# Eighteen weight remainders per layer move from GpSimd to VectorE

## The edit

All 30 remainders of a layer's mixer weights are made by VectorE, in the order in which TensorE uses them, and GpSimd's helper with its eighteen calls is dropped. On VectorE, `rest_first` makes four pieces instead of two (dadg, vqi, qk); the six pieces of the ab, ac and ah weights follow those of guv; the first half of the output weights is done in one call of four pieces ahead of the mixers' own remainders; the four of the second half stand behind the logits. TensorE waits on one semaphore where it waited on two.

```diff
@@ TensorE
-                        pe.wait_ge(w1_pool, 6 * l + 2 * i + 2)
-                        pe.wait_ge(w1_lo, 6 * l + 2 * i + 2)
+                        pe.wait_ge(w1_lo, 12 * l + 4 * i + 4)
...
-                pe.wait_ge(in_lo, 6 * l + 4)
+                pe.wait_ge(in_lo, 18 * l + 4)
...
-                pe.wait_ge(ab_lo, 6 * l + 6)
+                pe.wait_ge(in_lo, 18 * l + 10)
...
-                pe.wait_ge(out_lo, 6 * l + 2)
-                pe.wait_ge(in_lo, 6 * l + 6)
+                pe.wait_ge(in_lo, 18 * l + 14)
...
-                pe.wait_ge(out_lo, 6 * l + 6)
+                pe.wait_ge(in_lo, 18 * l + 18)
@@ VectorE
-                    for n in (2, 3):
+                    for n in range(4):
                         at = slice(n * 1024, (n + 1) * 1024)
                         dve.wait_ge(w1_hi, 12 * l + n0 + n + 1)
                         dve.tensor_tensor(w_l[:, s, at], m[:, s, at], f32(high[:, at]), ALU.subtract).then_inc(w1_lo, 1)
...
                 rest_in(6, (w_l[:, 3, :], m[:, 3, :]), w_l[:, 2, :], range(4))
+                rest_in(0, (fw_l[:, 0, :], blocks_w[:, 0, :]), fw_l[:, 1, :], (4, 5))
+                rest_in(2, (fw_l[:, 0, :], blocks_w[:, 0, :]), fw_l[:, 1, :], range(4))
                 taps(range(11, TAPS_FIRST))
...
-                rest_in(12, (w_l[:, 0, :], m[:, 0, :]), w_l[:, 2, :], (2, 3))
+                rest_in(10, (w_l[:, 0, :], m[:, 0, :]), w_l[:, 2, :], range(4))
...
+                rest_in(14, (w_l[:, 1, :], m[:, 1, :]), w_l[:, 3, :], range(4))
                 rest_of_mix(3, 3)
@@ GpSimd
-                rest_of(w1_hi, 12 * l, w_l[:, 2, :], m[:, 2, :], dadg_h, range(2), w1_pool)
-                rest_of(w1_hi, 12 * l + 4, w_l[:, 0, :], m[:, 0, :], vqi_h, range(2), w1_pool)
...
-                rest_of(w1_hi, 12 * l + 8, w_l[:, 1, :], m[:, 1, :], dadg_h, range(2), w1_pool)
-                rest_of(in_hi, IN_SUBS * l, fw_l[:, 0, :], blocks_w[:, 0, :], fw_l[:, 1, :], range(4, 6), ab_lo)
-                rest_of(in_hi, IN_SUBS * l + 2, fw_l[:, 0, :], blocks_w[:, 0, :], fw_l[:, 1, :], range(4), ab_lo)
...
-                rest_of(in_hi, IN_SUBS * l + 10, w_l[:, 0, :], m[:, 0, :], w_l[:, 2, :], range(2), out_lo)
...
-                rest_of(in_hi, IN_SUBS * l + 14, w_l[:, 1, :], m[:, 1, :], w_l[:, 3, :], (0,), out_lo)
...
-                rest_of(in_hi, IN_SUBS * l + 15, w_l[:, 1, :], m[:, 1, :], w_l[:, 3, :], (1, 2, 3), out_lo)
```

More of the change, by code:

```diff
@@ L460, in build @@
         in_hi, in_lo, h1_rounded, h1_ready = sem("in_hi"), sem("in_lo"), sem("h1_rounded"), sem("h1_ready")
-        w1_hi, w1_lo, w1_pool, ab_lo, out_lo = sem("w1_hi"), sem("w1_lo"), sem("w1_pool"), sem("ab_lo"), sem("out_lo")
+        w1_hi, w1_lo = sem("w1_hi"), sem("w1_lo")
         mix_rounded, mix_ready = sem("mix_rounded"), sem("mix_ready")
```

## What the kernel has to compute

```python
def hybrid_layer(x, ...):
    h = rmsnorm(x, g_mix)
    z = h @ w_in
    (a_b, a_c, a_h, g_u, g_v, q, k, v, q_idx, k_idx, w_idx, d_a, d_g) = jnp.split(z, cuts, axis=-1)
    y_a = short_conv_mixer(a_b, a_c, a_h, w_conv_a)
    y_b = gmlp_mixer(g_u, g_v, gmlp_ln_g, gmlp_ln_b, w_s, b_s)
    y_c = dsa_mixer(q, k, v, q_idx, k_idx, w_idx)      # indexer, top-k of 64, sparse attention
    y_d = conformer_conv_mixer(d_a, d_g, w_conf, b_conf, conf_ln_g, conf_ln_b)   # 31 taps
    x = x + jnp.concatenate([y_a, y_b, y_c, y_d], axis=-1) @ w_out
    hf = rmsnorm(x, g_ffn)
    return x + (jax.nn.silu(hf @ w_gate) * (hf @ w_up)) @ w_down
```

## Where the time went without the edit

| | us |
|---|---|
| time before, median of 3 runs (1367.84 to 1369.71) | 1369.15 |
| span of the profiled execution | 1367.6 |
| TensorE busy | 1209.1 |
| VectorE busy | 958.6 |
| ScalarE busy | 717.0 |
| GpSimd busy | 233.0 |
| first layer, start of da's first matmul in the trace | 30.25 |
| first layer, start of the output projection's first matmul | 142.6 |
| first layer, start of the feed-forward's first matmul | 180.7 |
| second layer, the same three | 389.0, 501.1, 539.2 |
| GpSimd's 18 remainders of the first layer, all | 47.6 |

### One profiled run, no edit

One profiled execution on the slowest core, in us unless ns is written; L12 is line 12 of the kernel. 1 busy time (PEld: TensorE's weight loads), 2 busy tenths in 40 slices (PEclk: granted clock), 3 DMA queues, 4 the chain that ended last, 5 costly groups with the idle time before them and its releaser, 6 DMA issues.

```text
span 1367.6 us, 19000 instructions
## 1 busy us (share of the span) xinstructions
PE 1209.1 (88%) x6784; PEld 1008.1 (74%) x6784; DVE 958.6 (70%) x1435; ACT 717.0 (52%) x995; POOL 233.0 (17%) x183
## 2 busy tenths in 40 slices
PE   4876979999885867999999799998669999999996
PEld 4656779999784756999994249567558888888885
DVE  5799565555469975655548884446689888898887
ACT  4332544444343234544426564452457888887885
POOL 4625000000137230000004350025510000000000
PEclk9987899999978969999999889999679999999999
DMA  9214014555903040455579740110517877778774
GB/s 383 104 62 185 0 62 185 184 188 184 367 24 123 15 171 1 154 187 185 187 310 391 301 171 1 62 62 1 245 46 279 327 279 299 307 281 324 277 283 155
DMA packets 21380, 251.40 MB, mean 184 GB/s; under 512 B 2886, under 2 KB 3014, under 8 KB 4682
## 3 DMA queue, kind: packets, MB, share of 16 engines
q1 hardware_dynamic: 21324, 250.68, 47.4%
HBM read 249.62 MB, written 1.05 MB: 183 GB/s over the span
## 4 chain that ended last, share of the span: by engine, by line
PE 72%; DVE 15%; issue 8%; ACT 2%; DMA 1%; POOL 1%; DVEq 0%; SPq 0%; POOLq 0%; ACTq 0%
PE bank L642 21%; PE bank L644 20%; PE bank L643 20%; PE bank L633 3%; PE bank L1130 2%; PE bank L1147 2%; DVE scratch L1695 2%; DMA m<-in_w_in 1%; DVE w_l L1655 1%; DVE h_l L1661 1%; DVE w_l L1922 1%; DVE w_l L2102 1%; PE bank L993 1%; DVE scratch L1749 1%; DVE scratch L1744 1%
## 5 line engine op out<-in xcount | busy, mean ns | idle before, releaser
L2102 DVE TENSOR_TENSOR w_l<-m,w_h 128x1024 fp32r<-128x1024 f32 x196 | 238.9, 1250 | 20.6 <-ACT w_h L1537 19.9
L644 PE MATMUL bank<-h_h,fw_l 128*128 128x256 f32 x800 | 224.2, 280 | 0.0
L642 PE MATMUL bank<-h_h,fw_h 128*128 128x256 f32 x704 | 199.4, 283 | 8.5 <-DVE h_l L1866 8.5
L1537 ACT ACTIVATE w_h<-m 128x1024 fp32r<-128x1024 f32 x200 | 198.0, 1051 | 15.8 <-DMA m<-in_experts 15.7
L643 PE MATMUL bank<-h_l,fw_h 128*128 128x256 f32 x704 | 197.6, 281 | 0.0
L1854 DVE TENSOR_TENSOR fw_l<-blocks_w,fw_h 128x1024 fp32r<-128x1024 f32 x132 | 153.5, 1218 | 0.0
L644 PEld LDWEIGHTS bank<-h_h,fw_l 128*128 128x128 f32 x800 | 152.0, 190 | 0.0
L642 PEld LDWEIGHTS bank<-h_h,fw_h 128*128 128x128 f32 x704 | 133.2, 189 | 10.7 <-issue 9.0
L1878 DVE TENSOR_TENSOR acts<-acts,bank 128x256 f32<-128x256 f32 x44 | 18.5, 420 | 173.6 <-ACT acts L1362 173.6
L643 PEld LDWEIGHTS bank<-h_l,fw_h 128*128 128x128 f32 x704 | 133.8, 190 | 1.8
L1362 ACT ACTIVATE acts<-bank 128x256 f32<-128x256 f32 x44 | 16.9, 384 | 222.8 <-PE bank L644 222.8
(11 more groups left out here) (382 smaller groups left out, 2907.0 us busy)
## 6 DMA issues: line engine op xcount, KB each, us to landing
m<-in_experts SPq DMA_DIRECT2D x50, 2048.0 KB, 7.3
blocks_w<-in_ffn SPq DMA_DIRECT2D x22, 2048.0 KB, 7.4
m<-in_w_in SPq DMA_DIRECT2D x11, 2048.0 KB, 14.0
blocks_w<-in_ffn SPq DMA_DIRECT2D x22, 1024.0 KB, 4.9
m<-in_w_ada SPq DMA_DIRECT2D x8, 2048.0 KB, 12.0
m<-in_w_out SPq DMA_DIRECT2D x6, 2048.0 KB, 7.1
blocks_w<-in_w_ada SPq DMA_DIRECT2D x4, 2048.0 KB, 9.0
blocks_w<-in_w_in SPq DMA_DIRECT2D x2, 2048.0 KB, 18.7
```

The source lines that it names most:

```text
L642: pe.matmul(out_, xh, wh, start=first and i == 0, stop=False, skip_group_check=True)
L644: ins = pe.matmul(out_, xl, wh, start=False, stop=last and i == n - 1, skip_group_check=True)
L1537: act.activation(w_h[:, c % 3, at], m[:, c % 4, at], ACT.Copy).then_inc(hi_ready, 1)
L2102: dve.tensor_tensor(w_l[:, c % 4, at], m[:, c % 4, at], f32(w_h[:, c % 3, at]), ALU.subtract).then_inc(lo_ready, 1)
```

## Measured

The kernel now needs 3.2% less time.

The kernel after the change takes 1326.01 us (median of 4 runs, 1324.88 to 1326.53) against 1369.43 us before (4 runs, 1367.84 to 1370.98): a ratio of 0.968, 95% interval 0.9666 to 0.9694, 43.4 us less. The profiled executions give the same step, 1367.6 to 1323.8 us.

A forecast was written before the change was run, and what follows sets the result against it. The prediction took VectorE's instruction list, slowed by GpSimd, to bound the mixers. Per layer, 6.8 us and 28.5 us of stretches saved, less 11.7 us of added remainders, net about 23; both layers 44 to 46, giving 1325 us, range 1314 to 1341.

The forecast's parts named there:

- first projection starts earlier: Up to TensorE's first projection: two own, two stretched and four stretched activation remainders become eight at full speed, about 6.8 us earlier.
- first taps not stretched: Between first projection and output projection: the first convolution taps lose their stretch beside GpSimd, 8.3 us a layer.
- first rotation not stretched: Between first projection and output projection: VectorE's first rotation loses its stretch beside GpSimd, 6.5 us a layer.
- top-k's taps not stretched: At top-k, before the output projection: the stretch beside GpSimd's subtractions goes, 5.5 us a layer.
- short convolution not stretched: Short convolution before the output projection: the stretch beside GpSimd's last subtractions goes, 6 us a layer.
- ten remainders added, less the qk pair's stretch of 2.2: VectorE's path gains two qk, six abac/ah, two output-weight remainders, 11.7 us; the remainder pair's 2.2 us stretch goes.
- GpSimd's rotation of q and k still holds VectorE: In the mixers: GpSimd's query/key rotation stays and costs VectorE some 6 us, before as after.
- whole layer, to the start of the feed-forward: Net gain of one layer's mixers: about 23 us, perhaps 1 less by a new wait; the feed-forward doesn't change.
- The two that the forecast named: TensorE's chief waits in the first layer's mixers: 7.0 us for the last activation remainder, 6.6 us for a weight remainder.
- the other side: Rival: stretches are VectorE's own, ten remainders before top-k add 11.7 us a layer, about 1392 us; slower given 0.03.
- VectorE finishes roughly one instruction for each of GpSimd's: In the mixers, while GpSimd runs, VectorE crawls: two taps take 4.67 us beside a GpSimd pair, 0.86 us alone.
- Both layers have the same shape: The second layer was taken to gain as the first, about 23 us each, 44 to 46 us for both.

## Afterwards

### Why the prediction was right, and what the runs showed of each step

The main cause: VectorE bounds the mixers, and an elementwise instruction of GpSimd that reads tensors from SBUF holds up VectorE's instructions beside it. With all the new work kept on VectorE and only GpSimd's eighteen instructions per layer put back, as products that nobody waits for, the kernel took 1398.6 us instead of 1326.0. That is 72.6 us for 36 instructions, 2.0 us each. Against the kernel before, where GpSimd was about as busy, the same run was 27 us slower: that is what the 36 added remainders cost on VectorE. The two together, by their ratios 71 less 27, give the 44 us gained. With eight fills in the place of each product, which write and read nothing, the kernel took 1328.6 us. Each third of the change undone alone cost time as well: 1344.5 us with six remainders of the output weights back on GpSimd, 1333.8 with those of ab, ac and ah, 1342.1 with the six early ones.

The forecast was 1325 us, and 1326.01 was measured. Step by step, for the first layer:

| step, us | forecast | measured |
|---|---|---|
| first projection starts earlier | 6.8 | 6.9 (7.5 in the traces, less the 0.7 that they differ by from the start) |
| first taps not stretched | 8.3 | 8.6 (11.78 to 3.20) |
| first rotation not stretched | 6.5 | 6.5 |
| top-k's taps not stretched | 5.5 | 5.5 |
| short convolution not stretched | 6 | 6.3 (8.56 to 2.29) |
| ten remainders added, less the qk pair's stretch of 2.2 | 9.5 | 9.4 |
| GpSimd's rotation of q and k still holds VectorE | 6 | 5.9 (17.4 for 11.6) |
| whole layer, to the start of the feed-forward | 23 | 24.2 (24.9 less 0.7) |

- That VectorE and not TensorE bounds the mixers held: the lead grew from 7.5 us at the first projection to 25.5 us at the output projection, and TensorE's waits for VectorE in the first layer fell from 42.8 to 21.4 us. The two that the forecast named, 7.0 and 6.6 us, are gone; two that it left out, 7.0 and 6.0 us, were as much of the matter and fell to 0.7 and to nothing. The waits that are left are for VectorE but for 0.5 us, the longest 9.9 us for the last tap.
- The 6.8 us up to the first projection were ascribed to instructions at full speed alone. These give 5.1 of the 6.9 us: two remainders and four of the activations took 5.00 + 7.23 us, four and four take 4.63 + 2.49. The rest is order: VectorE used to wait 2.10 us for the third rounded piece, as GpSimd had the first two, and now starts with the first.
- That the stretches were GpSimd's doing and not VectorE's own was what the forecast hung on; the other side was given as 1392 us. The products show it: two taps 0.87 us without GpSimd, 4.61 us beside two products. Over the whole span, the same 1471 instructions kept VectorE busy 999.7 us beside the products and 925.3 beside the fills.
- The rotation that stays did collide with the moved remainders, as the forecast counted: four and six remainders took 7.26 and 10.19 us. GpSimd pays too, 14.8 us for the rotation where the kernel before had 9.2; no wait for it shows.
- "VectorE finishes roughly one instruction for each of GpSimd's" held, and more exactly than it was put: beside each of GpSimd's subtractions one VectorE instruction is stretched and ends just behind it. Of the four short-convolution steps that took 5.83 us, two took 2.56 beside a subtraction each (which ended at 131.60 and 134.08 us, the steps at 131.88 and 134.36), and the other two, behind the last subtraction, 0.47. Where GpSimd pauses, short ones get through at full speed: two first taps took 0.47 each between subtractions that ended at 49.95 us and began at 50.80. What the count doesn't hold is the length. With 2.4 us for each stretched instruction, the run with products was expected at 1388 us and took 1398.6: the long ones, four 128x1024 remainders back to back, took 3.4 us each, close to the 2.34 of a product and the 1.16 of a remainder one after the other. The forecast's own sum did not suffer, since its terms were taken from rows.
- "Both layers have the same shape" missed in the first term. The second layer's first projection came 5.3 us earlier and not 6.8 (lead 24.6 us at the end of the first feed-forward, 29.9 at the projection). Only 2.3 of it lie at the remainders that the forecast counted. 3.0 were won ahead of them, mostly by a term that it didn't have: the two scalings of x took 5.62 us beside GpSimd's first pair and take 1.42 now. To the start of its feed-forward the second layer won 21.4 us, the first 24.2, where the forecast had about 23 for each. That the forecast of the time came out so close is in part luck: the two misses lie on opposite sides.
- Between the output projection and the feed-forward the lead fell, from 25.5 to 24.9 us and from 47.1 to 46.0, which the forecast didn't have. TensorE begins the output projection at its lower clock, and the kernel after stays there longer: 5.2 us for 3.9 in the first layer, 6.1 for 3.9 in the second. Half of these extra 1.3 and 2.2 us is what the lead lost.
- The lead of 46.0 us at the second feed-forward shrank to 43.8 at the end, in code that the change doesn't touch. Single profiles can't tell 2.2 us there from the spread of the runs (1.7 to 3.1 us), and no run was made for it: its cause stays open.

The Trainium skill, page "SBUF — State Buffer", section "Who interferes with whom", says that a VectorE instruction with two SBUF inputs contends with a GpSimd instruction that reads SBUF and not with one that only writes it. The runs agree on both counts: four remainders took 13.22 us beside the products and 4.62 beside the fills. The Trainium skill's page "Perfetto Trace Analysis", section "Optimizing Scalar/DVE Operations", warns that moving operations between VectorE and GpSimd "might not help"; here, having the 36 remainders on GpSimd cost 43 us in 1369.

### What to carry to other kernels

Work given to GpSimd beside a VectorE that bounds the stage isn't free, though nobody waits for it. Price it by what VectorE's neighbours lose in the timeline (2.0 us for each 128x1024 instruction here) against what VectorE would need for it itself (1.16 us). Look for groups of one line whose mean differs between places: the same taps at 0.43 us and at 2.3 us are the sign, and a dummy of the same form on the other engine, which nobody waits for, is the test. If such work must stay on GpSimd, it belongs where VectorE is idle, or beside instructions that a trace shows unslowed, as MAX8 here. That VectorE's instruction reads one tensor only isn't enough: a scaling was slowed too.

### What the runs showed of the hardware

- VectorE's blocked time is shown as busy time of the blocked instruction, not as a wait: its busy time in the page fell by 33.6 us while it was given 36 instructions more, and rose by 74.7 us (925.0 to 999.7), with no instruction added, when GpSimd ran products.
- The delay goes both ways. GpSimd's product of 128x1024 took 2.34 us at the least, and 3.0 to 3.3 us beside remainders of VectorE in a row; in the kernel before, its subtractions lay between 2.35 and 3.4 us.
- One VectorE instruction with two tensor inputs is held for each elementwise GpSimd instruction, about until that one ends: a tap of 0.47 us took 2.6 us beside a subtraction of 2.4 to 2.6 us, and 0.95 beside a step of the rotation that took 0.92.
- Not only two tensor inputs are touched. A scaling of VectorE with one tensor input, SBUF to SBUF, took 2.46 us beside a subtraction of GpSimd and 0.35 without one (first step of the short convolution), and a copy of 128x64 took 2.28 us beside one and 0.20 without. MAX8, with one input too, was not slowed: 0.62 us for two, beside a product and without. The page "SBUF — State Buffer", section "Who interferes with whom", of the Trainium skill counts `tensor_scalar` among the operations that can enter a mode with two ports, which contends; the trace agrees with the delay, and no run here shows the mode.
- TensorE's granted clock was 0.50 of full speed, 1.2 GHz, from 97 to 122 us of the kernel after. It had waited 9.9 us for the last tap, up to 100.04 us, and waited 3.2 us more before the output projection. That began at 0.43 us from matmul to matmul and ran at 0.23 us from 122.3 us on (granted clock 0.98 from 122 to 127 us). In the kernel before it was at 0.43 us for 3.9 us instead of 5.2.
